# Eight-core chunk-causal encoder layer: first weight casts without GpSimd, a run of zero products ahead of the first tile, and a new set of due times

### Which function is being tuned?

```python
def prompt_layer(x, p, ...):
    xn = rmsnorm(x, norm_in)
    h, bg, cg, zc, q, k, v, za = split(xn @ w_in)       # 1024 -> 8 x 512
    u  = cg * h
    yc = bg * short_conv(pad(u), conv_w) * silu(zc)     # 3 taps, causal
    ya = band_attention(q, k, v, own chunk + 8 past chunks of 64, rel_bias)
    ya = ya * silu(za)
    x  = x + concat(rmsnorm(yc), rmsnorm(ya)) @ w_out
    gate = sigmoid(rmsnorm(x) @ w_ple_gate)
    return x + gate * (p @ w_ple_proj)                   # then a final rmsnorm
```

### What does the change do?

The fourth piece of a weight chunk of the input projection went to GpSimd; now in the first six chunks, and in every second one after them, ScalarE casts it. Ahead of its first transpose TensorE now makes 16 products of 512 columns from a zeroed tile (`Pe`), once that tile has been set to zero. The plan counts a pair transpose (`TQ`) as 1.4 in place of 1.7 us of transfer, counts TensorE's first stretch as slow to 25 in place of 50 us, keeps the halves and heads of some operations in order by rule, and gets new due times throughout.

```diff
-CAST_BY = [("DVE", "ACT", "DVE", "POOL")[i % 4] if i < 64 else ("ACT", "DVE", "POOL", "DVE")[i % 4] for i in range(NW)]
+CAST_BY = [("DVE", "ACT", "DVE", "POOL" if i >= 24 and i // 4 % 2 else "ACT")[i % 4] if i < 64 else ("ACT", "DVE", "POOL", "DVE")[i % 4] for i in range(NW)]
...
-PERIOD = 25.93
+PERIOD = 25.8
...
-THEN = {"q": -2.01, "k": -2.38, "h": 2.58, "c": 12.62, "v": 12.82, "a": 18.67, "b": 21.74, "z": 19.28, "S": 15.54, "st": 36.07, "wo": 52.68, "g": 67.63}
-APART = -3.23, 4.79
-AFTER_S = 6.01
-SECOND, RAMP = 93.08, 19.62
+THEN = {"q": -3.37, "k": -4.5, "h": 2.21, "c": 12.62, "v": 12.82, "a": 19.63, "b": 19.65, "z": 17.3, "S": 15.9, "st": 35.65, "wo": 52.68, "g": 64.17}
+APART = -7.35, 5.4
+AFTER_S = 7.36
+SECOND, RAMP = 93.1, 20.84
...
-CAST_DUE = 30.89, 15.8
+CAST_DUE = 34.41, 9.85
...
+WARM = 16
...
-AHEAD, LAG, EARLY = 42.51, 0.15, 1
+AHEAD, LAG, EARLY = 41.4, 0.15, 5.93
...
-SLOW = (50.0, 1.35), (140.0, 1.12)
+SLOW = (25.0, 1.25), (140.0, 1.08)
...
-TRANSFER = {"L": 3.2, ..., "TQ": 1.7, ...}
+TRANSFER = {"L": 3.2, ..., "TQ": 1.4, ...}
...
+    for what, count in (("m1", 2), ("t", 2), ("gm", 2), ("gx", 2), ("m", 8), ("e", 8)):
+        for h in range(count):
+            work[what, n, h][0].append((what, n, h - 1) if h else (what, n - 1, count - 1))
...
-            PE.wait_ge(s_cst, 1)
+            PE.wait_ge(s_id, 2)
+            for _ in range(WARM):
+                T_.matmul(banks[0][:], lhsT=Pe[:, 0, 0, 0:128], rhs=Pe[:, 0, 0, 0:512], start=True, stop=True, skip_group_check=True)
...
-            V_.memset(Pe[:], 0.0)
+            V_.memset(Pe[:], 0.0).then_inc(s_id, 1)
```

More of the change, by code:

```diff
@@ L45, in wait_ge @@
             self.e.wait_ge(sem, n)
-PERIOD = 25.93
-FIRST = {"q": (12.87, 15.22), "k": (66.98, -21.69), "v": (-22.88, -42.16), "a": (20.86, 17.34), "h": (42.27, 27.6), "c": (32.55, 7.43), "b": (71.31, 1.31), "z": (30.91, -17.68), "S": (20.05, 26.47), "st": (60.07, 3.98), "wo": (82.37, -31.45), "g": (83.6, 7.02)}
-THEN = {"q": -2.01, "k": -2.38, "h": 2.58, "c": 12.62, "v": 12.82, "a": 18.67, "b": 21.74, "z": 19.28, "S": 15.54, "st": 36.07, "wo": 52.68, "g": 67.63}
-APART = -3.23, 4.79
-AFTER_S = 6.01
@@ L57 @@
-SECOND, RAMP = 93.08, 19.62
-CAST_DUE = 30.89, 15.8
-LOADER = "SP"
-LAST = {29: {"q": 0.15, "k": -23.16, "v": -4.04, "h": 7.75, "c": 0.46, "a": 27.95, "b": -14.47, "z": 3.06, "S": 1.05, "st": 13.19, "wo": -15.56, "g": 11.98}, 30: {"q": 2.52, "k": -9.54, "v": -4.93, "h": 2.6, "c": -1.26, "a": 12.71, "b": -1.77, "z": -2.14, "S": -0.68, "st": 4.37, "wo": -24.96, "g": -0.53}, 31: {"q": -5.33, "k": -8.54, "v": -2.26, "h": -9.6, "c": 17.44, "a": 1.5, "b": -11.65, "z": 7.18, "S": 11.66, "st": 16.31, "wo": 0.24, "g": -0.82}, 32: {"q": -7.11, "k": -7.03, "v": 2.66, "h": -19.5, "c": 10.43, "a": 11.86, "b": -15.45, "z": 17.84, "S": 12.82, "st": 4.37, "wo": 6.92, "g": 10.2}}
@@ L64 @@
-SLACK = {"x": 0.08, "ystore": 1.79, "Tx": 4.44, "fin": 1.5, "sqx": 5.1, "scx": 0.42, "TQ": 0.29, "Tm": 1.28}
-LATE = {"x": -41.71, "sqx": -11.88, "rx": -8.82, "scx": -31.54, "Tx": -25.58, "q": 8.08, "k": 13.84, "v": -5.52, "a": 9.86, "sa": -20.65, "h": 12.21, "u": -9.41, "b": 10.9, "z": 16.49, "sz": -12.32, "sqc": 3.52, "y": 12.12, "sqa": 1.11, "rd": 13.38, "rr": -4.63, "ys": 14.78, "Ty": -14.31, "sqm": 15.1, "rm": 22.13, "scm": 15.92, "Tm": 2.19, "sqf": -12.77, "rf": 25.91, "fin": 28.89, "ystore": -3.94, "m1": 8.53, "t": 1.49, "gm": -19.16, "gx": -24.02, "m": -1.53, "e": 10.06, "TQ": 3.1, "hist": 15.73, "taps": 17.53, "pT": -19.75}
@@ L67 @@
-AHEAD, LAG, EARLY = 42.51, 0.15, 1
+PERIOD = 25.8
+FIRST = {"q": (-26.59, 20.74), "k": (75.62, -20.25), "v": (-27.48, -38.21), "a": (31.54, 24.35), "h": (60.06, 48.17), "c": (9.74, -0.22), "b": (66.36, -21.41), "z": (20.66, -4.53), "S": (17.13, 10.61), "st": (70.96, 2.56), "wo": (76.19, -36.91), "g": (88.58, 23.45)}
+THEN = {"q": -3.37, "k": -4.5, "h": 2.21, "c": 12.62, "v": 12.82, "a": 19.63, "b": 19.65, "z": 17.3, "S": 15.9, "st": 35.65, "wo": 52.68, "g": 64.17}
+APART = -7.35, 5.4
+AFTER_S = 7.36
@@ new lines @@
+SECOND, RAMP = 93.1, 20.84
+CAST_DUE = 34.41, 9.85
+LOADER = "SP"
+WARM = 16
+LAST = {29: {"q": -3.3, "k": -11.05, "v": -2.68, "h": 7.34, "c": 5.67, "a": 23.94, "b": -2.97, "z": 1.59, "S": 6.62, "st": 1.59, "wo": -14.5, "g": -1.69}, 30: {"q": 1.07, "k": -4.76, "v": -6.97, "h": 3.48, "c": 10.9, "a": -1.51, "b": 1.43, "z": 7.55, "S": -0.04, "st": 15.47, "wo": -18.45, "g": -0.95}, 31: {"q": -8.77, "k": -1.48, "v": 0.53, "h": -5.11, "c": -2.51, "a": 0.67, "b": -7.89, "z": -10.37, "S": 7.27, "st": 24.24, "wo": 14.52, "g": -18.6}, 32: {"q": -6.42, "k": -3.11, "v": -2.24, "h": -18.34, "c": -8.73, "a": 9.52, "b": -21.39, "z": 15.06, "S": 15.37, "st": 19.76, "wo": 7.34, "g": -1.08}}
@@ new lines @@
+SLACK = {"x": 0, "ystore": 1.62, "Tx": 5.61, "fin": 1.48, "sqx": 4.89, "scx": 0, "TQ": 0.38, "Tm": 1.28}
+LATE = {"x": -35.02, "sqx": -12.36, "rx": -4.74, "scx": -37.29, "Tx": -22.8, "q": 16.17, "k": 11.92, "v": -9.24, "a": 7.83, "sa": -22.85, "h": 11.19, "u": 0.19, "b": 14.77, "z": -1.63, "sz": -10.57, "sqc": 0.05, "y": 16.25, "sqa": 2.52, "rd": 3.08, "rr": -0.29, "ys": 6.59, "Ty": -23.66, "sqm": 27.43, "rm": 18.94, "scm": 3.53, "Tm": 4.45, "sqf": -13.4, "rf": 47.03, "fin": 46.33, "ystore": -10.81, "m1": 7.92, "t": 1.27, "gm": -13.73, "gx": -27.57, "m": -3.06, "e": 1.41, "TQ": 20.38, "hist": 17.15, "taps": 24.72, "pT": -14.39}
@@ L75 @@
 FIXED = {"S": 0.4, "V": 0.1, "e": 0.35, "m": 0.15}
-SLOW = (50.0, 1.35), (140.0, 1.12)
-TRANSFER = {"L": 3.2, "gain": 1.6, "rel": 1.2, "x": 1.6, "Tx": 2.0, "TQ": 1.7, "Ty": 1.0, "Tm": 2.0, "ystore": 1.6, "ko": 0.8, "vo": 0.8, "co": 0.3, "pT": 0.3, "ck": 0.9, "cv": 0.9}
+SLOW = (25.0, 1.25), (140.0, 1.08)
+TRANSFER = {"L": 3.2, "gain": 1.6, "rel": 1.2, "x": 1.6, "Tx": 2.0, "TQ": 1.4, "Ty": 1.0, "Tm": 2.0, "ystore": 1.6, "ko": 0.8, "vo": 0.8, "co": 0.3, "pT": 0.3, "ck": 0.9, "cv": 0.9}
 BEFORE, AFTER = 0.6, 1.15
@@ L177, in cast_before @@
 def cast_before(n):
-    return [("W", max(i for i in range(n) if CAST_BY[i] == e), 0) for e in ("DVE", "ACT", "POOL")]
+    return [("W", max(i for i in range(n) if CAST_BY[i] == e), 0) for e in ("DVE", "ACT", "POOL") if e in CAST_BY[:n]]
 def pe_needs(u):
```

### What did one profiled run look like?

The page is one execution under the profiler, slowest core; times in us unless marked ns, Lnnn a source line. Parts: engine busy times, 40 slices in busy tenths (PEclk is TensorE's granted clock), DMA queues, the critical chain, the costliest instruction groups (busy, mean ns, idle before and its releaser), DMA issues.

```text
span 963.9 us, 33913 instructions; the slowest of 8 cores (954.6 to 963.9 us)
## 1 busy us (share of the span) xinstructions
PE 877.2 (91%) x12976; PEld 628.6 (65%) x12976; DVE 658.5 (68%) x1263; ACT 580.0 (60%) x1155; POOL 289.3 (30%) x455
## 2 busy tenths in 40 slices
PE   2786889998999999999999999999999999988964
PEld 2674656665676767777767777776777766766621
DVE  3668576676676777776776777777767777576833
ACT  4434547575666666665666666666666676765532
POOL 3544324122223321222333223222222222320623
PEclk9998799999999999999999999999999999999988
DMA  8999958655766677688576668675666766665972
GB/s 264 338 298 292 234 88 149 125 115 88 135 140 107 130 136 131 118 135 136 97 126 127 112 134 116 127 136 122 122 126 119 124 117 111 164 104 117 146 93 77
DMA packets 281392, 136.85 MB, mean 142 GB/s; under 512 B 259600, under 2 KB 268048, under 8 KB 278032
## 3 DMA queue, kind: packets, MB, share of 16 engines
q1 hardware_dynamic: 271872, 128.31, 65.0%
q0 software_dynamic: 9360, 6.36, 5.6%
HBM read 57.22 MB, written 19.94 MB: 80 GB/s over the span
## 4 chain that ended last, share of the span: by engine, by line
PE 61%; DMA 16%; DVE 6%; SPq 6%; issue 5%; ACT 4%; POOL 1%; DVEq 0%; ACTq 0%; POOLq 0%
PE bk L569 26%; DMA PT<-Pe 11%; PE bk L665 9%; PE bk L564 7%; PE bk L652 5%; PE bk L655 5%; SPq L1182 4%; PE scores L604 3%; PE pv L632 3%; DMA VC<-wa 3%; ACT Pe L787 2%; PE bk L675 2%; PE scores L612 2%; DVE nm L959 1%; DMA late<-late 1%
## 5 line engine op out<-in xcount | busy, mean ns | idle before, releaser
L569 PE MATMUL bk<-xsT,Win 128*128 128x128 bf16 x6336 | 385.5, 221 | 15.8 <-POOL Win L1136 12.5
L569 PEld LDWEIGHTS bk<-xsT,Win 128*128 128x128 bf16 x6336 | 364.1, 99 | 24.0 <-issue 17.1
L787 ACT ACTIVATE Pe<-scores,nm 128x640 bf16<-128x640 f32 (+4 forms) x264 | 198.8, 757 | 96.6 <-DVE nm L959 88.9
L959 DVE TENSOR_REDUCE nm<-scores 128x1 f32<-128x640 f32 (+4 forms) x264 | 194.9, 775 | 64.9 <-PE scores L612 64.6
L665 PE MATMUL bk<-Wg,late 128*128 128x512 bf16 x528 | 127.6, 385 | 4.5 <-DMA late<-late 4.0
L564 PE MATMUL bk<-Win,xsT 128*128 128x512 bf16 x528 | 126.3, 385 | 3.8 <-DVE st L978 2.5
L1102 POOL TENSOR_TENSOR xr<-xr,gt 128x512 f32<-128x512 f32 x66 | 86.1, 1306 | 108.2 <-DVE gt L1003 107.1
L665 PEld LDWEIGHTS bk<-Wg,late 128*128 128x128 bf16 x528 | 49.8, 99 | 62.1 <-issue 8.9
L991 DVE SCALAR_TENSOR_TENSOR xr<-bk,st,xr 128x512 f32<-128x512 f32 x66 | 49.1, 748 | 55.2 <-PE bk L655 55.2
L564 PEld LDWEIGHTS bk<-Win,xsT 128*128 128x128 bf16 x528 | 48.0, 99 | 56.6 <-issue 7.5
L1003 DVE SCALAR_TENSOR_TENSOR gt<-gt,bk 128x512 f32<-128x512 f32 x66 | 45.2, 686 | 54.0 <-ACT gt L804 53.4
(11 more groups left out here) (126 smaller groups left out, 1093.9 us busy)
## 6 DMA issues: line engine op xcount, KB each, us to landing
xr<-xa SPq DMA_DIRECT2D x33, 512.0 KB, 4.7
ya<-xr SPq DMA_DIRECT2D x33, 512.0 KB, 3.4
Wg<-wa SPq DMA_DIRECT2D x8, 1024.0 KB, 14.5
Wout<-wa SPq DMA_DIRECT2D x6, 1024.0 KB, 10.9
KC<-wa SPq DMA_DIRECT2D x6, 1024.0 KB, 14.6
VC<-wa SPq DMA_DIRECT2D x5, 1024.0 KB, 7.8
pT<-pa POOLq DMA_DIRECT2D x33, 64.0 KB, 2.7
PT<-Pe SPq DMA_TRANSPOSE x132, 3.9
```

What stands on the lines that cost most here:

```text
L569: i = T_.matmul(bank[:, 128 * j:128 * j + 128], lhsT=Win[:, d, f:f + 128], rhs=X[:, d, :], start=(d == 0), stop=(d == 7), skip_group_check ...
L787: S_.activation(out=Pe[:, j % 2, e, lo:640], in_=scores_ps[:, e, lo:640], func=AF.Exp, bias=nm[:, n % 2, h:h + 1], accum_out=su[:, n % 2, ...
L959: V_.tensor_reduce(out=nm[:, n % 2, h:h + 1], in_=scores_ps[:, e, keys_from(n):640], axis=mybir.AxisListType.X, op=ALU.max, negate=True).t ...
```

### How fast was the old version?

| | |
|---|---|
| time, median of 3 runs (lowest to highest) | 969.42 us (967.84 to 969.92) |
| the profiled execution's own time | 964.98 us |
| its span on the slowest core | 963.9 us |
| spans of the 8 cores | 954.6 to 963.9 us |
| TensorE busy | 877.2 us, 91% of the span |
| VectorE, ScalarE, GpSimd busy | 658.5, 580.0, 289.3 us |
| read from and written to HBM | 57.22 MB, 19.94 MB |

### Faster or slower?

The changed kernel takes 981.62 us (median of 6 runs, 977.51 to 987.66), the kernel before, run beside it, 969.01 us: 12.6 us slower by the two medians. The profiled execution of the changed kernel took 987.66 us (span 986.6 us), the slowest of its six, and that of the kernel before 964.98 us; so the two traces lie further apart than the medians, and a difference between them overstates the loss.

The account below looks back on a forecast made before the run. TensorE was taken to bound the middle (busy 677.9 of 700 us), weights the stretch ahead. Casts 2, zeros 1, order 3 and the end half a microsecond made 6.5 us: 963 us, range 953 to 973 us.

Parts of the forecast that it names:

- the gain of 3 us taken for the order in the middle: Middle, 200 to 900 us: new order cuts TensorE's waits for transposed exponentials, 13.5 of 22.1 us idle; 3 us gained.
- due 1.35 us later behind their scores: Middle: the plan's new due times put value products 1.35 us later behind their scores, though transposes count 0.3 us shorter.
- one wait row that stood for 13.5 us: Middle, 200 to 900 us: TensorE's 13 waits for transposed exponentials, 13.5 of its 22.1 us idle.
- a way to lose there: Middle: too-short transpose counts make TensorE wait, 13 us lost and the gain gone, about 979 us; slower given 0.25.
- 2 us for casts: Start: TensorE's four waits for GpSimd's casts, 12.5 us, shrink as chunks are ready sooner; 2 to 4 us, 2 taken.
- The 1 us for the zeros: Start: products of zeros run in idle time; half the first projection's 3.57 us at stake if TensorE is at speed; 1 us.
- The half microsecond at the end: End of the kernel: the new order was taken to gain half a microsecond there.

### Why was the prediction wrong?

The forecast was 963 us, 6.5 us faster; measured were 981.62 us, some 14 us slower by the ratio of 1.0146. The main cause is a collision in the middle of the kernel. In 15 of the 16 tiles in which GpSimd issues a 128 KB load of cached keys or values, the new order puts that load 0.22 us (median) behind the DMA transpose of the fourth pair's exponentials; the old order did so in 5 of the 16 and left 2.6 to 3.3 us in the others. In the changed kernel the transpose lands 6.15 us after its issue, and 4.16 us where the loads are moved away (tiles 9 to 22, all 8 cores), and TensorE waits for it. With only those loads moved to another moment of the tile the changed kernel took 957.59 us, a ratio of 0.9907 to the kernel before, and TensorE's idle time from 300 to 700 us fell from 22.4 to 2.9 us.

The step that failed is the gain of 3 us taken for the order in the middle, on the ground that the value products are "due 1.35 us later behind their scores". The sign was wrong: from 300 to 700 us TensorE's idle time rose by 15.1 us, against 9.0 us gained from 140 to 300 and from 700 to 900 us. A due time only ranks the units that the plan counts as ready; it doesn't say how far apart two units stand on the chip. There the room, from the transpose's issue to when TensorE reaches its reader, shrank from 5.69 to 4.85 us in the mean of tiles 8 to 27, and the transpose got slower, from 4.46 to 5.46 us. Either alone cost little. In the kernel before, where the load went out close behind in five tiles (landing after 5.32 us, room 5.47 us), TensorE waited 0.41 us per tile; in the changed kernel with the loads moved away the little room cost 0.06 us. Both together cost 1.37 us in each of the 15 tiles. With the products placed behind one more projection, the transposes as late as ever, the wait was 0.04 us and the time 971.28 us, a ratio of 1.0041. In the kernel before, moving the loads brought only 4.6 us.

The forecast had read one wait row that stood for 13.5 us, and named a way to lose there: transposes counted 0.3 us too short, a third of the 132 costing 0.3 us each. The wait was the right one, but that its 13 us came near the 14 measured is chance, as the mechanism was another: one transpose of the four in a tile, in the 15 tiles alone, and late because of a load that the forecast never looked at. After about 700 us, when the loads are done, the changed kernel idles less than the old one (4.1 us for 9.8 up to 900 us), with the transposes counted as short as elsewhere. The Trainium skill has the rule that would have pointed there: "DMA: Bandwidth & Descriptors", section "Issuing engines are not separate DMA queues", says that transfers of all issuing engines run on the same 16 DMA engines and interleave. The trace agrees: a transpose from SyncE's queue landed after 6.15 us with a load from GpSimd's close behind it, and after 4.16 us without.

The smaller terms. The forecast took 2 us for casts that are ready 0.4 to 1.1 us sooner. For the first wait the lower end came true: from the landing of the second weight chunk to the first projection it is 1.77 us for 2.26, on every core, with the zeros or without them. But the sum did not follow: TensorE's waits that the profile puts down to casts were 10.9 us up to 60 us and are 11.2 us now (ScalarE's 5.7, GpSimd's 3.6, VectorE's 1.9, means of the cores), since the chunks land no sooner, the fourth at 26.1 us in both kernels and the twelfth at 54.8 us for 52.3. TensorE's idle time from 20 to 140 us is 26.6 us for 24.6. The 1 us for the zeros is not shown either: without them the changed kernel took 983.12 us, a ratio of 1.0169 with an interval that holds 1.0146. Behind the zeros TensorE waits some 4 us for weights, and only on two of the 8 cores is the first projection then faster (2.4 and 2.6 us; 3.4 to 3.6 us on the others, as without them). The half microsecond at the end became a loss in idle time, 27.3 us for 20.0 in the mean of the cores. Part of it seems to come from the order at the end, in which both earlier gates are spent before the last output projection and nothing covers the last gate's wait of 8.0 us. With the old order there that wait was 3.5 us, but other waits came up, and the idle time was 24.1 us; the ratio, 1.0118 (1.0064 to 1.0171), leaves open what the end costs in time.

Without the collision the new order may be a little better than the old one: 0.9907 against 0.9952 for the old order with its loads moved as well, though these two intervals, 0.9873 to 0.9941 and 0.9927 to 0.9977, overlap.

### What carries over to other kernels?

When an order is planned anew, list for each transfer that an engine waits for what else is issued within its flight, on every queue, the rarely used ones too; a wait that comes once per tile, in only those tiles in which another transfer runs, points to its partner. Look at all tiles and not at one or at a median: that the old order had the same collision in five tiles could be read from its trace beforehand. Read the room and the landing of the tightest transfer as two numbers: a change that takes a little from each can cost more than either row of the profile lets one expect. A background load that nobody waits for soon belongs away from the transfer whose reader stands close behind. Here a move of one place in GpSimd's order, to 10 us behind that transpose, was worth 23 us; it then stood 2.9 us behind the next tile's first transpose, whose reader had 8 us of room.

### What did the runs show of the hardware?

In the changed kernel a DMA transpose of 128 x 1280 bf16 issued by SyncE landed after 6.15 us when GpSimd issued a 128 KB load 0.2 us behind it, and after 4.16 us when only that load was moved away. The load was held up too: it landed after 5.7 us there, and after 3.5 us where it ran 10 us away from the transpose. In the kernel before, with the load as close and the next load of SyncE's own 3 to 5 us behind, the transpose landed after 5.32 us; with the load 2.6 to 3.3 us behind it, after 4.18 us; with the load moved away, after 4.01 us. A 512 KB load of SyncE's own, issued 1.46 us behind the same transpose, with no load of GpSimd's near, came with those 4.16 us.

The zeros did raise TensorE's clock: the first tile's 8 transposes took 0.61 us with them and 1.01 us without, on every core. Behind the waits that followed it fell and rose again: on the slowest core the 8 transposes at 21.85 us took 0.61 us and those at 23.37 us 1.01 us, and the granted clock was 0.91 up to 20 us and 0.83 from 20 to 40 us. In the kernel before the same columns read 1.00 although its first transposes took 1.01 us, so in the first microseconds the time of a known group of products says more than that column. What was put ahead of a wait for weights lasted through it on two cores of eight.
